# Block of fox attention, mLSTM and SwiGLU on 8 cores: some on-chip tiles at other byte addresses

## What was changed

Two tiles are declared 32 bytes per partition larger, and the part that is used starts 16 bytes into them. The low parts of the first ring thus move by 16 bytes; what lies between it and `own_hi` moves by 32; `own_hi` moves by 48; all that is declared behind it moves by 64, the activations `actT_hi` and `actT_lo` and the second ring among it. `W_raw0` and `W_hi0` stay. Instructions, their order and their waits are the same.

```diff
         W_raw0 = sb("W_raw0", [P, RAW_BASE, SLOT])
         W_hi0 = sb("W_hi0", [P, RING, SLOT], F32R)
-        W_lo0 = sb("W_lo0", [P, RING, SLOT], F32R)
+        W_lo0_room = sb("W_lo0", [P, RING * SLOT + 8], F32R)
+        W_lo0 = W_lo0_room[:, 4:4 + RING * SLOT].rearrange("p (r n) -> p r n", n=SLOT)
         ident = sb("ident", [P, P])
...
-        own_hi = sb("own_hi", [P, KT, P], F32R)
+        own_hi_room = sb("own_hi", [P, KT * P + 8], F32R)
+        own_hi = own_hi_room[:, 4:4 + KT * P].rearrange("p (k t) -> p k t", t=P)
```

## What the kernel has to compute

```python
def hybrid_mixer(x, g_mix, w_in, ...):
    h = rms_norm(x, g_mix)
    proj = h @ w_in
    (qa, ka, va, fa, qb, kb, vb, ib, fb, ob, ga, gb) = jnp.split(proj, split_points, axis=-1)
    ...
    ya = fox_attention(qa, ka, va, logf_a).reshape(B, S, FOX_WIDTH)
    ...
    hb = mlstm_chunkwise(qb, kb, vb, logi_b, logf_b)
    yb = (head_layer_norm(hb, g_mlstm_h) * jax.nn.sigmoid(ob.astype(jnp.float32))).astype(x.dtype)
    merged = jax.nn.sigmoid(ga) * (ya @ w_fox_out) + jax.nn.sigmoid(gb) * (yb @ w_mlstm_out)
    return merged @ w_o

def swiglu_ffn(x, g_ffn, w_gate, w_up, w_down):
    h = rms_norm(x, g_ffn)
    return (jax.nn.silu(h @ w_gate) * (h @ w_up)) @ w_down

def reference(x, ...):
    x = x + hybrid_mixer(x, ...)
    x = x + swiglu_ffn(x, ...)
    return x
```

## Baseline

| | before |
|---|---|
| time, median of 3 | 396.14 us (396.11 to 396.77) |
| the profiled execution: its time | 396.3 us |
| its span, slowest core (core 3) | 394.5 us |
| spans of the other cores | 391.7 to 393.1 us |
| TensorE (PE) busy | 387.9 us, 98% |
| VectorE (DVE) busy | 260.4 us, 66% |
| ScalarE (ACT) busy | 215.5 us, 55% |
| share of PE in the chain that ended last | 93% |
| granted clock, mean of core 3 | 0.996 |
| read from HBM | 77.14 MB |

### Profiler output for the unedited kernel

The page is one execution under the profiler, slowest core; times in us unless marked ns, Lnnn a source line. Parts: engine busy times, 40 slices in busy tenths (PEclk is TensorE's granted clock), DMA queues, the critical chain, the costliest instruction groups (busy, mean ns, idle before and its releaser), DMA issues.

```text
span 394.5 us, 5135 instructions; the slowest of 8 cores (391.7 to 394.5 us)
## 1 busy us (share of the span) xinstructions
PE 387.9 (98%) x2028; PEld 316.8 (80%) x2028; DVE 260.4 (66%) x304; ACT 215.5 (55%) x265; POOL 56.8 (14%) x53
## 2 busy tenths in 40 slices
PE   6999999999999999999999999999999999999997
PEld 5888868888888888888887788897567888888896
DVE  3560031555999222649359977878677999999982
ACT  4657451811223351332478666447739998787850
POOL 1141450020603202566010000100000000000000
PEclk8999999999999999999999999999999999999999
DMA  7999622315111105820425769898498999999931
GB/s 191 320 333 331 201 69 61 158 59 106 54 53 47 61 15 169 236 90 0 159 108 163 265 214 293 269 363 261 132 327 292 326 334 345 331 321 324 335 146 55
DMA packets 29144, 78.09 MB, mean 198 GB/s; under 512 B 8720, under 2 KB 9976, under 8 KB 29120
## 3 DMA queue, kind: packets, MB, share of 16 engines
q1 hardware_dynamic: 22984, 76.31, 58.1%
q10 hardware_dynamic: 5736, 0.90, 1.9%
q0 software_dynamic: 400, 0.55, 0.5%
HBM read 77.14 MB, written 0.55 MB: 197 GB/s over the span
## 4 chain that ended last, share of the span: by engine, by line
PE 93%; ACT 3%; DVE 2%; DMA 1%; issue 1%; SPq 0%; ACTq 0%; DVEq 0%
PE PS L493 7%; PE PS L494 7%; PE PS L492 7%; PE PS L928 5%; PE PS L926 5%; PE PS L927 5%; PE PS L505 4%; PE PS L507 4%; PE PS L506 4%; PE PS L560 4%; PE PS L561 4%; PE PS L568 4%; PE PS L794 3%; PE PS L783 3%; PE PS L785 3%; PE PS L784 3%
## 5 line engine op out<-in xcount | busy, mean ns | idle before, releaser
L1003 ACT ACTIVATE W_hi<-W_raw 128x1024 fp32r<-128x1024 f32 x113 | 116.0, 1056 | 61.8 <-PE PS L494 17.4
L473 DVE TENSOR_TENSOR W_lo<-W_raw,W_hi 128x1024 fp32r<-128x1024 f32 x104 | 123.2, 1226 | 35.7 <-ACT W_hi L1003 35.5
L492 PE MATMUL PS<-W_hi,actT_hi 128*128 128x512 f32 x128 | 49.9, 390 | 0.0
L494 PE MATMUL PS<-W_hi,actT_lo 128*128 128x512 f32 x128 | 49.8, 389 | 0.0
L493 PE MATMUL PS<-W_lo,actT_hi 128*128 128x512 f32 x128 | 49.8, 389 | 0.0
L473 POOL TENSOR_TENSOR W_lo<-W_raw,W_hi 128x1024 fp32r<-128x1024 f32 x9 | 23.5, 2615 | 100.3 <-ACT W_hi L1003 100.3
L926 PE MATMUL PS<-W_hi,h_hi 128*128 128x512 f32 (+1 forms) x96 | 36.6, 382 | 0.0
L928 PE MATMUL PS<-W_hi,h_lo 128*128 128x512 f32 (+1 forms) x96 | 35.7, 372 | 0.0
L927 PE MATMUL PS<-W_lo,h_hi 128*128 128x512 f32 (+1 forms) x96 | 35.7, 371 | 0.0
L492 PEld LDWEIGHTS PS<-W_hi,actT_hi 128*128 128x128 f32 x128 | 24.0, 188 | 5.0
L494 PEld LDWEIGHTS PS<-W_hi,actT_lo 128*128 128x128 f32 x128 | 24.0, 188 | 5.0
(11 more groups left out here) (238 smaller groups left out, 682.4 us busy)
## 6 DMA issues: line engine op xcount, KB each, us to landing
W_raw<-w_slots SPq DMA_DIRECT2D x125, 512.0 KB, 8.8
xT<-x_by_dim SPq DMA_DIRECT2D x6, 512.0 KB, 12.7
X_first<-x SPq DMA_DIRECT2D x5, 512.0 KB, 19.0
X_more<-x SPq DMA_DIRECT2D x3, 512.0 KB, 19.3
xT<-x_by_dim SPq DMA_DIRECT2D x3, 256.0 KB, 6.2
W_raw<-w_slots SPq DMA_DIRECT2D x2, 256.0 KB, 4.9
rstd_bc<-rstd_row ACTq DMA_DIRECT2D x1, 512.0 KB, 3.8
x_own<-x SPq DMA_DIRECT2D x1, 512.0 KB, 9.7
```

Of the source, the lines that this page charges most:

```text
L473: return engine.tensor_tensor(lo, raw(n), hi.bitcast(F32), ALU.subtract)
L492: pe.matmul(PS[:, t, :], actT_hi[:, k, tok], hi[:, cols], start=k == 0, stop=False)
L494: last = pe.matmul(PS[:, t, :], actT_lo[:, k, tok], hi[:, cols], start=False, stop=k == KT - 1)
L1003: act.activation(parts(n)[0], raw(n), ACT.Copy).then_inc(hi_set, 1)
```

## Forecast, written ahead of the run

The prediction took TensorE to set the time, its pace unchanged and no instruction, byte or wait added or removed: 396.1 + 0 = 396.1 us, with a range of 393.8 to 398.6 us.

## On the chip

Change in run time: +1.6%.

| | before | after |
|---|---|---|
| time, median of 4 | 396.12 us (395.14 to 396.77) | 402.3 us (401.52 to 403.35) |
| ratio, 95% interval | | 1.0157 (1.013 to 1.0183) |
| span of the slowest core in the profiled execution | 394.5 us | 399.7 us |
| mean span of the eight cores | 392.8 us | 398.7 us |
| PE busy | 387.9 us | 393.7 us |

The change made the kernel 1.6% slower, 6.2 us.

A forecast was written before the change was run, and what follows sets the result against it.

The forecast's parts named there:

- What bounds the kernel: Whole kernel: TensorE sets the time, busy in all of both stretches, and paces nearly all of the chain of waits.
- the pace is the same for many pairs of addresses; I take it to stay: Matmuls on low parts (389 or 390 ns) and in SwiGLU (226 ns each): address doesn't matter, change 0 us.
- The way to the slower side: 240 matmuls on low parts or moved high part: 16-byte offset collides operands, about 10 ns each, 398.5 us; chance slower 0.27.
- The way to the faster side: Matmul pace: it already holds such a collision and the new distances end it, 393.7 us; chance of faster 0.27.
- VectorE's subtraction: Writes into the first ring, 1218 ns: mostly hidden, but 100 ns more each could reach TensorE between 330 and 370 us.

## Looking back

### Why the prediction was wrong

The prediction was 396.1 us, no change, with a range up to 398.6 us; the kernel took 402.3 us.

**The main cause.** The pace of the matmuls depends on the distance in memory between the tile that TensorE streams and the tile that it loads as weights, modulo 256 bytes. Before, all large operands lay multiples of 512 bytes apart, so every distance was 0, and matmuls of 512 columns started every 226.7 ns. The change put the activations 64 bytes off the high parts in the first weight ring (the first four places for the split weights, in use throughout) and 48 off the low parts; there matmuls start every 232.6 to 234.3 ns. That is 4.8 us over the 758 matmuls on all tokens' activations and 1.1 us in the SwiGLU stage, of 5.9 us that the mean span grew. Three runs show it, beside 396.39 us for the kernel before: moving everything by 64 bytes, which keeps the distances, took 396.69 us; moving the activations alone by 256 bytes took 396.35 us; the 64 bytes without the offsets of 16 bytes took 401.57 us. With the activations alone moved by 64 or 128 bytes the whole times were taken at a lowered clock, but the stretches at the full clock had 229 to 233 ns. For the 16 bytes the distance explains the loss as well, but no run separates it from a cost of the odd address itself.

**What bounds the kernel: right.** It said that TensorE alone paces nearly all of the kernel. TensorE (PE) holds 93% of the chain of waits before and after, and the loss is all in its pace.

**The step that failed: "the pace is the same for many pairs of addresses; I take it to stay".** It read 389 or 390 ns for three pairs of tiles "in quite different places" (low parts with the activations as weights, the same with the roles exchanged, low parts with the own tokens) as independence of place. They were different tiles at the same place modulo 512 bytes: a sample of one distance. The order of the declarations would have said so: with the unused tile of 320 bytes ahead of them, the activations come a multiple of 512 bytes behind the rings. Nor did the SwiGLU stage, which it read as a further case with the second ring in use, add another distance: the eleven matmuls read there were on the first ring, and after the change the like eleven start every 233 ns instead of 226.

**The way to the slower side: right in kind, too small.** It named a collision of the streamed and the stationary operand, and priced it at 10 ns on the 240 matmuls that touch low parts, 2.4 us. It tied it to the 16 bytes alone. With the 16 bytes alone the kernel lost 3.95 us, since matmuls on a high part ahead of another high part, with no moved operand, slowed as well (226.7 to 233.6 ns). With the 64 bytes alone, which the prediction gave no price, it lost 5.2 us. The growth per matmul on the first ring was 5 to 8 ns in the mean of each group, less than the 10 assumed; the number of matmuls was what was mis-sized. The 240 are only three groups of the kernel's 462 matmuls on a low part, and the growth was on all 758 on the activations, high parts too, and, in the SwiGLU stage, mainly on the 185 or so that use the first ring.

**The way to the faster side: no run showed it.** No distance was faster than 226.7 ns; 0 and 256 bytes are the best tried.

**VectorE's subtraction: no cost there.** The prediction named it as a second place where the 16 bytes could cost. It takes 1218 ns in the median before and after the change.

The Trainium skill says in "TensorE: Matmul & The Clock Gate", section "Step-by-step: what each phase is for", that TensorE reads the memory through two independent ports, one for the streamed operand and one for the weights, and that back-to-back matmuls of 512 columns are 215.7 ns apart. By that alone the distance between the two operands would not matter and the time would have stayed. The traces of these float32r matmuls disagree, with 226.7 ns at distance 0 and 229 to 234 ns at other distances, and the measurement decides. In "SBUF — State Buffer", section "🔬 SBUF: two separate sides", the Trainium skill says that among the engines' accesses PE never waits on anyone. As to VectorE, ScalarE and GpSimd the trace agrees: the distances in after are 232.55 ns on average with the other engines quiet and with them busy.

What stays open is which two reads meet. That the operands' distance matters is shown. That the streaming of one matmul meets the loading of the next one's weights is an inference: a weight load begins 2 to 4 ns after the start of the matmul ahead of it, before and after the change. Its recorded duration is 188 ns in both, so the record doesn't show the load itself as longer. No run took the weight loads apart from the matmuls.

### What to carry to other kernels

Where TensorE paces a kernel, work out the addresses of the operands that are streamed and loaded side by side, and keep them at a distance of 0 modulo 256 bytes, by unused tiles if need be. This is measured here for matmuls of 512 columns on float32r operands. Small tiles declared ahead of large ones shift everything behind them: here an unused tile of 64 bytes between the ring and the activations cost 1.25% of the kernel. And before a row of before is read as "the address doesn't matter", look whether it has more than one distance in it.

### What the runs showed of the hardware that was not expected

The effect has a fixed rhythm. With the 64 bytes alone 231 and 236 ns between starts alternate; with the 16 bytes alone they repeat in a row of fifteen, and a matmul whose own operands are at distance 0 is slow too. A distance of 64 bytes costs 6.6 ns one way (weights streamed) and 2.2 ns the other (activations streamed), 128 bytes cost 5.9 and 6.1 ns.

At a lowered clock it vanishes. In the run with the activations moved by 64 bytes, the stretches with a granted clock of 0.81, between the two levels of 1.2 and 2.4 GHz, have 262.6 ns between starts for the activations at distance 64 and 262.6 ns for the own tokens at distance 0, where the full clock, 2.4 GHz, gave 233.3 ns (weights streamed) and 230.6 ns.
